# Memory keys and prompt memory handed over with the contracted dimension first

## The diff under test

`kernel()` hands `cache_mem_k` over as (batch, d, head, token) and `mem_prompt` as (128, 16, 256), features on the partitions. The prompt memory is loaded straight into `memT`, after the last split of `u` (whose space it takes); its load into slot 2, its transposes and copies go. The memory keys are loaded with d on the partitions, and the scores read them from the slot: 32 matmuls of 256 columns in place of 64 of 128, without transposes and copies. The queries' weights take slots 2 and 1 (1 and 2 before), and the loads of that stage are issued as keys 0, values' weights 0, keys 1, values' weights 1, values 0 and 1 (before: keys 0 and 1, values' weights 0 and 1, values 0 and 1). The exponents and the scaling of the prompt's probabilities, which stood between the copies of the keys, are put between the splits of the values' weights. Lines that only take away copies and waits of the old way are cut.

```diff
-    p_min = Phase(plan, 1, [(2, 1)], 0, 0, (2,))
     p_mk = Phase(plan, 1, [two] * 2, 4, 4, (2, 0))
-    p_xq = Phase(plan, 1, [two] * 2, 4, 4, (1, 2))
+    p_xq = Phase(plan, 1, [two] * 2, 4, 4, (2, 1))
...
-            mp = a["mem_prompt"].rearrange("b (t p) d -> (b t) p d", p=P)
-            load(p_min, 0, 0, raw[2][:, 0:D], mp[0])
-            sp.dma_start(raw[2][:, D:2 * D], mp[1]).then_inc(landed[2], 16)
+            sp.wait_ge(x_ulo, 4)
+            sp.dma_start(memT[:], a["mem_prompt"]).then_inc(mem_in, 16)
             with sp.Fori(1, 4) as i:
                 wo_loads(i)
...
-            for ph, name in ((p_xk, "cache_mem_k"), (p_xv, "cache_mem_v")):
-                for u in range(2):
-                    if ph is p_xv:
-                        load(p_mv, 0, u, full(p_mv, u), wt("w_xv")[:, :, u * 256:u * 256 + 256])
-                for u in range(2):
-                    load(ph, 0, u, raw[ph.slot(u)][:].rearrange("p (b c) -> p b c", c=XH * DH),
-                         a[name][0, 4 * u:4 * u + 4].rearrange("b (m p) h d -> p (b m) (h d)", p=P))
+            for u in range(2):
+                load(p_xk, 0, u, raw[p_xk.slot(u)][:].rearrange("p (b c) -> p b c", c=XH * MEM),
+                     a["cache_mem_k"][0, 4 * u:4 * u + 4].rearrange("b d h m -> d b (h m)"))
+                load(p_mv, 0, u, full(p_mv, u), wt("w_xv")[:, :, u * 256:u * 256 + 256])
+            for u in range(2):
+                load(p_xv, 0, u, raw[p_xv.slot(u)][:].rearrange("p (b c) -> p b c", c=XH * DH),
+                     a["cache_mem_v"][0, 4 * u:4 * u + 4].rearrange("b (m p) h d -> p (b m) (h d)", p=P))
...
             tile_hi(p_mv, 0)
             tile_hi(p_mv, 1)
-            for n in range(0, 16, 2):
-                act.wait_ge(d_tr, n + 1)
-                act.wait_ge(d_ss, n + 1)
-                a_copy(xKT[0][:], B[2 + n % 4][:].rearrange("p (h c) -> p h c", c=P)).then_inc(d_kta, 1)
-                if n == 2:
+            act.wait_ge(c_step, c_x)
+            for h in range(XH):
+                for r in range(2):
+                    last = nc.scalar.activation(xP[:, h, r, :], xP[:, h, r, :], ACT.Exp, bias=xmx[:, h, r:r + 1], accum_out=xsm[:, h, r:r + 1])
+                last.then_inc(c_exp, 1)
+                if h == 0:
                     tile_hi(p_mv, 2)
...
-            tile_hi(p_mv, 3)
             act.wait_ge(c_sstep, c_sx)
             for u in range(2):
                 last = nc.scalar.activation(xDP[:, u, :], xDP[:, u, :], ACT.Exp, bias=smx[:, u:u + 1], accum_out=ssm[:, u:u + 1])
             last.then_inc(c_sstep, 1)
+            tile_hi(p_mv, 3)
...
             kv_evac(p_mv, mvT, 0)
...
+            kv_evac(p_mv, mvT, 1)
+
+            def p_norm(h):
+                dve.wait_ge(c_exp, h + 1)
...
+            p_norm(0)
+            p_norm(1)
             dve.wait_ge(c_sc, 1)
             dc.run(nc.vector.tensor_copy(xDP[:], B[6][:].rearrange("p (u c) -> p u c", c=MEM)))
...
             tile_lo(p_mv, 2)
+            p_norm(2)
             dve.wait_ge(c_sstep, c_sp)
...
+            p_norm(3)
             tile_lo(p_mv, 3)
...
             pe.wait_ge(d_q, 4 * NB + 1)
-            k_scores(p_xk, 0, 0, xKT, 0, xsrc, xscore)
+            for u in range(2):
+                s = p_xk.slot(u)
+                pe.wait_ge(landed[s], p_xk.landed(0, u))
+                for h in range(XH):
+                    for m in range(4):
+                        last = one(B[6][m * NS:(m + 1) * NS, u * MEM:(u + 1) * MEM], xqpad[:, 4 * u + m, h * NS:(h + 1) * NS],
+                                   raw[s][:, (m * XH + h) * MEM:(m * XH + h + 1) * MEM], start=h == 0, stop=h == XH - 1)
+                last.then_inc(slot_read[s], 1)
             pe.drain().then_inc(c_sc, 1)
...
     blob, dec = constants()
+    inputs["cache_mem_k"] = np.asarray(inputs["cache_mem_k"]).transpose(0, 1, 4, 3, 2)
+    inputs["mem_prompt"] = np.asarray(inputs["mem_prompt"]).reshape(MEM, KT, P).transpose(2, 1, 0)
```

More of the change, by code:

```diff
@@ L355, in build @@
         smx, ssm = put("c_smax", [P, 2]), put("c_ssum", [P, 2])
-        xKT = [put(f"c_KT{n}", [P, 4, P]) for n in range(2)]
         assert top[0] <= xn_end
@@ L415, in build @@
             "p_summed rsum_ready p_transposed pt_copied pv h_rows h_transposed h_ready h_hi h_lo")
-        d_tr, d_ss, d_kta, d_ktd = sems("c_", "k_transposed scores_done k_copied_even k_copied_odd")
+        mem_in = sem("c_memory_in")
         x_u, x_uhi, x_ulo, x_out, x_back = sems("x_", "u_ready u_hi u_lo stored loaded_again")
@@ L724, in squares @@
                     pc.run(nc.gpsimd.tensor_tensor(total[:], total[:], sq[:, m % 2, :], ALU.add))
-            gp.wait_ge(tp_even, 5 + 4)
-            gp.wait_ge(tp_odd, 4 + 4)
+            gp.wait_ge(mem_in, 16)
             for m in range(KT):
@@ L1062, in _ @@
                 hi(p_wo, 0, j // 2, j, src256(p_wo.slot(j // 2), j % 2))
[L1064 to L1067, removed]
             for j in range(4):
-                if j < 2:
-                    mem_copy(4 * j)
-                    mem_copy(4 * j + 2)
                 hi(p_wo, 1, j // 2, j, src256(p_wo.slot(j // 2), j % 2))
@@ L1089, in q_hi @@
                     g_hi(xh, xT, 16, k)
-            act.wait_ge(tp_even, 5 + 4)
-            act.wait_ge(tp_odd, 4 + 4)
+            act.wait_ge(mem_in, 16)
             for j in range(4):
@@ L1117, in _ @@
             tile_hi(p_mv, 1)
-            for n in range(0, 16, 2):
-                act.wait_ge(d_tr, n + 1)
-                act.wait_ge(d_ss, n + 1)
-                a_copy(xKT[0][:], B[2 + n % 4][:].rearrange("p (h c) -> p h c", c=P)).then_inc(d_kta, 1)
-                if n == 2:
-                    tile_hi(p_mv, 2)
[L1124 to L1129, removed]
-            tile_hi(p_mv, 3)
+            act.wait_ge(c_step, c_x)
[4 more added lines that the diff above has]
+                if h == 0:
+                    tile_hi(p_mv, 2)
             act.wait_ge(c_sstep, c_sx)
@@ L1736, in wo_body @@
                         add_to_x(p_wo, i - 1, j + 2, j + 2, ds(i * 4 + (j - 2), 1))
[L1737 to L1741, removed]
             wo_body(0, True)
             for j in range(4):
-                if j < 2:
-                    mem_copy(4 * j + 1)
-                    mem_copy(4 * j + 3)
                 lo(p_wo, 1, j // 2, j, src256(p_wo.slot(j // 2), j % 2))
@@ L1781, in q_evac @@
                 nc.vector.scalar_tensor_tensor(xq[:, t, :], G[p_xq.bank(t)][:, 0:NT], SCALE, qr[:], ALU.mult, ALU.mult).then_inc(evac_done[p_xq.bank(t)], 1)
-            dve.wait_ge(tp_even, 5 + 4)
-            dve.wait_ge(tp_odd, 4 + 4)
             for j in range(4):
@@ L1829, in _ @@
             kv_evac(p_mv, mvT, 0)
[L1830 to L1845, removed]
+            kv_evac(p_mv, mvT, 1)
+            def p_norm(h):
+                dve.wait_ge(c_exp, h + 1)
+                dc.run(nc.vector.reciprocal(xsm[:, h, :], xsm[:, h, :]))
+                dc.sync()
+                last = nc.vector.tensor_tensor(xP[:, h, :, :], xP[:, h, :, :], xsm[:, h, :].unsqueeze(2).broadcast_to([P, 2, MEM]), ALU.mult)
+                if h == XH - 1:
+                    last.then_inc(c_step, 1)
+                else:
+                    dc.run(last)
+            p_norm(0)
+            p_norm(1)
             dve.wait_ge(c_sc, 1)
@@ L2286, in _ @@
             mo_body(4, False, True)
[L2289 to L2307, removed]
             pe.wait_ge(d_tab, 48)
@@ L2312, in _ @@
             pe.wait_ge(a_kc, 4)
-            pe.drain().then_inc(d_ss, 2)
             def half_tile(ph, i, c, rh, rl, read, at_least):
@@ L2420, in _ @@
                 pa_body(i)
[L2422 to L2429, removed]
             wo_out = [G[p_wo.bank(j)][:, 0:NT] for j in range(2)]
@@ L2448, in _ @@
                 tile(p_wo, 0, j // 2, j, j)
[L2449 to L2454, removed]
             for i in range(1, 3):
@@ L2496, in _ @@
             mem_tile(p_mv, 1)
[L2498 to L2505, removed]
-            pe.wait_ge(d_q, 4 * NB + 1)
-            k_scores(p_xk, 0, 0, xKT, 0, xsrc, xscore)
+            pe.wait_ge(d_q, 4 * NB + 1)
+            for u in range(2):
[6 more added lines that the diff above has]
+                last.then_inc(slot_read[s], 1)
             pe.drain().then_inc(c_sc, 1)
```

## The computation

```python
def memory_kv(mem, norm_mem, w_xk, w_xv):
    B, M, _ = mem.shape
    mn = rms_norm(mem, norm_mem)
    return ((mn @ w_xk).reshape(B, M, XATTN_HEADS, XATTN_DH),
            (mn @ w_xv).reshape(B, M, XATTN_HEADS, XATTN_DH))

def cross_attend(xn, mem_k, mem_v, w_xq, w_xo):
    B, T, _ = xn.shape
    q = (xn @ w_xq).reshape(B, T, XATTN_HEADS, XATTN_DH) * (XATTN_DH ** -0.5)
    s = jnp.einsum('bthd,bmhd->bhtm', q, mem_k).astype(jnp.float32)
    p = jax.nn.softmax(s, axis=-1).astype(mem_v.dtype)
    o = jnp.einsum('bhtm,bmhd->bthd', p, mem_v).reshape(B, T, XATTN_W).astype(xn.dtype)
    return o @ w_xo
```

## Where the time went without the edit

| what | value |
|---|---|
| time, median of 3 runs | 2040.88 us (2039.55 to 2041.5) |
| time of the profiled execution | 2040.39 us, span 2038.8 us |
| busy TensorE / its weight loads | 1960.9 us (96%) / 1889.6 us (93%) |
| busy VectorE / ScalarE / GpSimd | 1249.6 us (61%) / 737.1 us (36%) / 189.5 us (9%) |
| moved by DMA | 384.75 MB, mean 189 GB/s |
| chain that ended last | TensorE 80%, VectorE 6%, DMA 5%, ScalarE 3%, issue 3%, GpSimd 2% |
| mean granted TensorE clock | 0.985 |

### Profiler output for the unedited kernel

One profiled execution on the slowest core, in us unless ns is written; L12 is line 12 of the kernel. 1 busy time (PEld: TensorE's weight loads), 2 busy tenths in 40 slices (PEclk: granted clock), 3 DMA queues, 4 the chain that ended last, 5 costly groups with the idle time before them and its releaser, 6 DMA issues.

```text
span 2038.8 us, 40401 instructions
## 1 busy us (share of the span) xinstructions
PE 1960.9 (96%) x16314; PEld 1889.6 (93%) x16314; DVE 1249.6 (61%) x1500; ACT 737.1 (36%) x881; POOL 189.5 (9%) x261
## 2 busy tenths in 40 slices
PE   6999999999999989999999899999999999999997
PEld 5988998999899978899998799999999999999996
DVE  5365566345777778675765776666544566666444
ACT  4343434343323223243453433333323333333333
POOL 4010111111000000003800410000000000000000
PEclk7999999999999999999999999999999999999998
DMA  8435536454888788875655455555455555554553
GB/s 272 136 109 173 168 115 191 148 179 147 292 288 296 280 295 324 289 226 197 207 183 173 156 164 163 164 163 164 128 162 170 190 164 163 164 164 157 156 166 103
DMA packets 305939, 384.75 MB, mean 189 GB/s; under 512 B 6194, under 2 KB 279250, under 8 KB 305058
## 3 DMA queue, kind: packets, MB, share of 16 engines
q1 hardware_dynamic: 300466, 365.36, 54.2%
q0 software_dynamic: 4896, 18.13, 3.0%
q10 hardware_dynamic: 496, 0.11, 0.0%
HBM read 370.70 MB, written 12.88 MB: 188 GB/s over the span
## 4 chain that ended last, share of the span: by engine, by line
PE 80%; DVE 6%; DMA 5%; ACT 3%; issue 3%; POOL 2%; SPq 1%; ACTq 0%; DVEq 0%; POOLq 0%
PE bank L2040 18%; PE bank L2041 18%; PE bank L2048 18%; PE bank L2052 5%; PE bank L2594 5%; PE bank L2593 5%; PE bank L2598 5%; DMA raw<-w_in_dram 3%; DVE w_lo L1231 2%; PE bank L2056 2%; ACT w_hi L761 2%; PE bank L2325 1%; DVE raw L1504 1%; PE bank L2321 1%; PE bank L2322 1%
## 5 line engine op out<-in xcount | busy, mean ns | idle before, releaser
L1231 DVE TENSOR_TENSOR w_lo<-raw,w_hi 128x2048 fp32r<-128x2048 f32 (+2 forms) x281 | 599.7, 2135 | 456.6 <-ACT w_hi L761 448.0
L2040 PE MATMUL bank<-xn_hi,w_hi 128*128 128x288 f32 x3088 | 843.7, 299 | 12.8 <-DVE xn_lo L1752 5.6
L2041 PE MATMUL bank<-xn_lo,w_hi 128*128 128x288 f32 x3088 | 837.6, 298 | 0.0
L761 ACT ACTIVATE w_hi<-raw 128x2048 fp32r<-128x2048 f32 (+2 forms) x281 | 496.1, 1767 | 738.0 <-PE bank L2048 452.2
L2040 PEld LDWEIGHTS bank<-xn_hi,w_hi 128*128 128x128 f32 x3088 | 585.6, 190 | 24.8 <-issue 11.0
L2041 PEld LDWEIGHTS bank<-xn_lo,w_hi 128*128 128x128 f32 x3088 | 585.5, 190 | 0.1
L2048 PE MATMUL bank<-xn_hi,w_lo 128*128 128x288 f32 x3120 | 448.5, 296 | 4.2 <-DVE w_lo L1231 4.2
L2048 PEld LDWEIGHTS bank<-xn_hi,w_lo 128*128 128x128 f32 x3120 | 426.3, 189 | 5.0 <-DVE w_lo L1231 4.7
L2593 PE MATMUL bank<-f_hi,w_hi 128*128 128x288 f32 x704 | 191.5, 296 | 0.0
L2594 PE MATMUL bank<-f_lo,w_hi 128*128 128x288 f32 x704 | 190.9, 297 | 0.0
L2593 PEld LDWEIGHTS bank<-f_hi,w_hi 128*128 128x128 f32 x704 | 132.5, 188 | 0.1
(11 more groups left out here) (447 smaller groups left out, 1915.7 us busy)
## 6 DMA issues: line engine op xcount, KB each, us to landing
raw<-w_in_dram SPq DMA_DIRECT2D x44, 2048.0 KB, 8.6
raw<-w_ffn_gate_dram SPq DMA_DIRECT2D x22, 2048.0 KB, 8.1
raw<-w_ffn_up_dram SPq DMA_DIRECT2D x22, 2048.0 KB, 8.1
raw<-w_ffn_down_dram SPq DMA_DIRECT2D x32, 1408.0 KB, 6.5
raw<-cache_k_dram SPq DMA_DIRECT2D x64, 512.0 KB, 5.2
raw<-cache_v_dram SPq DMA_DIRECT2D x64, 512.0 KB, 7.8
raw<-w_out_dram SPq DMA_DIRECT2D x8, 2048.0 KB, 9.2
w_pm_raw<-w_proj_m_dram SPq DMA_DIRECT2D x8, 1024.0 KB, 7.2
```

What stands on the lines that cost most here:

```text
L761: nc.scalar.activation(like(wh[ph.half(c)], src), src, ACT.Copy).then_inc(hi_ready, 1)
L1231: nc.vector.tensor_tensor(like(wl[ph.half(c)], src), src, like(wh[ph.half(c)], src).bitcast(F32), ALU.subtract).then_inc(slot_read[ph.slot ...
L2040: mm(out, wh[half][:, k, :], rh[:, k, 0:n], start=k == 0, stop=False)
L2041: mm(out, wh[half][:, k, :], rl[:, k, 0:n], start=False, stop=False)
```

## Expected

TensorE was taken to set the time from output projection through cross attention; savings of 3.7, 1.5, 3.5 and 11.4 us sum to 20.1 us, rounded down for later loads: 2040.9 to 2021 us, range 2015 to 2029.

## On the chip

The kernel now needs 0.99% less time.

The kernel after the change takes 2020.86 us (median of 4 runs, 2018.69 to 2021.39), beside 2041.19 us for the kernel before (4 runs, 2039.55 to 2043.33): a ratio of 0.9901, 95% interval 0.9887 to 0.9916, or 20.3 us.

A forecast was written before the change was run, and what follows sets the result against it.

The forecast's parts named there:

- The memory scores lose 11.4 us: Between the prompt's scores and sample attention: 15.9 us of exchange become 3.7 us of matmuls plus 0.8 us new wait.
- The overlap that the sum needed: In the memory scores: 32 matmuls of 256 columns run four at a time into a bank's four row groups, 3.7 us.
- The first half of w_xv comes earlier, 3.5 us go: At value tile 0: its slot frees 8.3 us earlier, removing TensorE's 1.92 us split wait and the tile's 1.7 us overrun.
- The prompt memory's transposes give 3.7 us: In the output projection: 16 + 16 transposes, 1.75 us each group, leave TensorE's chain with a small wait: 3.7 us.
- the earlier reload of x 1.5 us: In the output projection: x reloads earlier without the old prompt memory load beside it; TensorE gains 1.5 us, uncertain.
- The loads that now come later in the queue: Second group of w_out and second half of w_xv, queued behind prompt memory and keys; the sum was rounded down for such loads.
- The way to the other side: Three loads 8.3 us late, each with a 1.9 us split, lose more than 20 us: about 2051 us; chance of slower 0.04.

## Review

### Why the prediction was right

The main cause of the 20.3 us is that TensorE no longer transposes the samples' memory keys. With the keys' part of the change alone, the stage from the prompt's scores to the sample attention went from 39.26 to 27.43 us, exactly as in the full change, and the kernel took 2030.56 us beside 2040.95 us. With 64 idle transposes put back into the changed kernel, that stage grew by 8.58 us. The trace of the kernel before shows that they were not hidden behind the copies there: for 14.98 of the 15.95 us of that exchange TensorE was busy, in 16 rounds of 0.59 us for four transposes and about 0.36 us for four matmuls. So of the 11.83 us, 8.6 to 9.4 us are the transposes themselves. The 64 old matmuls of 128 columns took some 5.8 us, the 32 of 256 columns take 3.66 us, which is another 2.1 us; what is left are waits. That the matmuls gave 2.1 us is read from the two traces and was not tried by itself.

**"The memory scores lose 11.4 us": right, 11.83 us measured.** I had taken 15.9 us of exchange away, added 3.7 us for 32 matmuls, by the rate at which four matmuls into four row groups of a bank ran in the sample attention, and allowed 0.8 us for the softmax that follows closer. The matmuls took 3.66 us. TensorE stood some 0.3 us for the remainder of the next weights (0.45 us from one matmul to the next, where 0.12 us is the step), where I had allowed 0.8. The overlap that the sum needed shows in the same trace: 8 matmuls of 256 columns over the full width took 3.47 us, 32 of 32 output rows each took 3.66 us, 3.8 times as fast for each. The Trainium skill, "TensorE: Matmul & The Clock Gate", section "Measured speedup vs the span model", tells of such column tiles running together, 2.38 times for three of them with 512 columns. The trace agrees that they run together: here it is four of them, with 256 columns, at 3.8 times.

**"The first half of w_xv comes earlier, 3.5 us go": right, 3.65 us measured.** With the slots and the order of the loads changed alone, the stage shrank by the same 3.65 us. TensorE waited there for the split of the memory values' weights, which had only just landed, and the tile behind the wait was slow. I had counted 1.92 us of wait and 1.7 us for the tile that ran long. The second is a stretch of 3.4 us at a granted clock of 0.52 behind the wait, and it went with the wait. But such a stretch does not follow every wait there: with only the prompt memory's part changed, TensorE waited 2.82 us at that place and the clock stayed at 1.00, so that the stage there shrank by 0.57 us with the wait still in it. The slow stretch came in two of the three traces that have the wait, so these 1.7 us are no sure gain, and why it failed to come in the third is open.

**"The prompt memory's transposes give 3.7 us, the earlier reload of x 1.5 us": right in the sum to 0.7 us, and the second term was mis-sized.** The stage gained 4.55 us: 4.0 us from the transposes, 0.55 us from the reload. VectorE's wait for the reload did fall from 3.93 to 0.53 us. What I had not followed is the next thing that TensorE needs: its bank comes free by a sum that VectorE makes after the next weights' remainder, and that waits for ScalarE, which waits for the first tile. TensorE stands 1.65 us for it. This term was told as uncertain, and the two terms above came out 0.6 us larger together, so the errors nearly cancel in the sum.

**The loads that now come later in the queue cost nothing that shows.** With the change, TensorE's tiles of the output projection follow each other at 6.39 to 6.40 us, and none of its waits from the queries to the sample attention ends with a load. The way to the other side, three loads each a full 8.3 us late, did not come about.

**What the whole time does not show.** That the time came out within 0.2 us of the forecast is luck: runs of one kernel lie up to 16 us apart (the kernel before, 2034.54 to 2050.31 us), and the same changed kernel, measured again, took 2023.5 us beside 2039.48 us, a gain of 16.5 us by the ratio of 0.9919. The three parts, each changed alone, add up to 15.3 us by their ratios (0.9946, 0.9998 and 0.9981), and to 20.06 us by the stage that each is meant to shorten, where the full change has 20.03 us. That the gains add up thus rests on the traces. For the prompt memory's part, only the trace bears out its worth. Alone it measured 0.9998 of before (0.9984 to 1.0012), and its removal from the changed kernel left the medians 1.5 us apart with runs 8 to 10 us apart. The stage was 4.4 to 4.6 us shorter with the part than without it in all eight traces. The 918 us ahead of the change, in which all these kernels do the same work, took between 915.5 and 921.4 us, and why they vary so was not tried. The four traces with this part lie between 915.5 and 921.0 us there, the four without it between 916.2 and 921.4 us, so nothing in them ties the scatter to it; whether it costs something there is open.

### What to carry to other kernels

A transpose on TensorE between matmuls cost its own time here, where TensorE set the end, though its copy out was nearly all hidden (0.59 us for four, 14.98 of 15.95 us busy); a layout that the host prepared took it away, and no wait for the reordered loads shows in the trace. When such a block is cut out, look for the chain that now comes closest: here the softmax comes 0.3 us behind TensorE, so that still fewer matmuls at this place should gain next to nothing, which was not tried. And where parts of a change are worth less than the scatter of whole runs, the distance between marks that both traces have tells them apart: each of the three changed stages, with the same part in it, came out within 0.2 us in every run, but for one wait that cost 0.57 us less. The stretches that the change leaves alone did not: the first took between 915.5 and 921.4 us, the last between 914.6 and 915.5 us.

### What the runs showed that was not expected

- The length of the wait alone does not decide whether a half-speed stretch follows. After 1.92 us and 1.86 us of standing still (the kernel before, and the keys' part alone) the granted clock was 0.5 for 3.4 us; after 2.82 us (the prompt memory's part alone) it stayed at 1.00. Each is one profiled execution, and the cause is open.
- Work that is the same in all runs, ahead of the change, took 915.5 us in one execution and 917.6 us in another of the same changed kernel, more than half of what the smallest part of the change is worth.
